# A causal convolution of four taps: diagonal matmuls on TensorE, or three passes of VectorE over a sum begun by ScalarE

**Profiler page.** One profiled execution on the slowest core, in us unless ns is written; L12 is line 12 of the kernel. 1 busy time (PEld: TensorE's weight loads), 2 busy tenths in 40 slices (PEclk: granted clock), 3 DMA queues, 4 the chain that ended last, 5 costly groups with the idle time before them and its releaser, 6 DMA issues.

```text
span 3160.8 us, 48516 instructions; the slowest of 8 cores (3143.3 to 3160.8 us)
## 1 busy us (share of the span) xinstructions
PE 2943.4 (93%) x15154; PEld 1379.3 (44%) x15154; DVE 1689.5 (53%) x3994; ACT 1052.8 (33%) x1744; POOL 774.7 (25%) x1378
## 2 busy tenths in 40 slices
PE   4679899979999999999999999999999999999996
PEld 2334444434444444444444444444444444444442
DVE  1344655463546656466455655466564664557436
ACT  3332332433332333324332343423333243322110
POOL 1332142413131141312231141411314122311001
PEclk8789999989999999999999999999999999999998
DMA  9348888965656566655665665664666556645642
GB/s 202 55 71 122 127 131 127 141 114 87 94 82 100 81 94 95 95 94 88 101 94 79 98 105 82 95 94 81 94 94 94 94 87 101 94 67 98 116 75 73
DMA packets 284369, 309.46 MB, mean 98 GB/s; under 512 B 12216, under 2 KB 275032, under 8 KB 284120
## 3 DMA queue, kind: packets, MB, share of 16 engines
q0 software_dynamic: 272512, 269.04, 57.7%
q1 hardware_dynamic: 11608, 37.31, 4.0%
HBM read 566.71 MB, written 8.65 MB: 182 GB/s over the span
## 4 chain that ended last, share of the span: by engine, by line
PE 75%; DVE 9%; issue 5%; DMA 5%; ACT 3%; POOL 1%; DVEq 0%; ACTq 0%; SPq 0%; POOLq 0%
PE PS L860 24%; PE PS L869 24%; PE PS L756 10%; PE PS L843 6%; PE PS L798 4%; PE PS L786 3%; DMA MR<-w_in 3%; DVE WS L1076 2%; DVE XF L1199 1%; PE PS L852 1%; DVE LST L1184 1%; DMA LNB<-ln_b 1%; DVE XF L1202 1%; PE PS L743 1%; ACT L913 1%
## 5 line engine op out<-in xcount | busy, mean ns | idle before, releaser
L869 PE MATMUL PS<-FR,H 128*128 128x512 bf16 x4096 | 929.6, 382 | 26.2 <-DVE XF L1221 20.9
L860 PE MATMUL PS<-XB,FR 128*128 128x512 bf16 x4096 | 919.4, 380 | 8.8 <-DVE XF L1221 3.6
L869 PEld LDWEIGHTS PS<-FR,H 128*128 128x128 bf16 x4096 | 396.9, 98 | 500.0 <-issue 45.9
L860 PEld LDWEIGHTS PS<-XB,FR 128*128 128x128 bf16 x4096 | 393.5, 98 | 474.6 <-issue 23.8
L756 PE MATMUL PS<-XB,MR 128*128 128x512 bf16 x2048 | 500.3, 394 | 32.8 <-DMA MR<-w_in 29.6
L1208 DVE TENSOR_TENSOR H<-H 128x512 bf16<-128x512 bf16 x512 | 214.2, 425 | 566.9 <-ACT H L998 562.5
L998 ACT ACTIVATE H<-PS 128x512 bf16<-128x512 f32 x512 | 291.4, 596 | 391.3 <-PE PS L860 390.5
L1221 DVE TENSOR_TENSOR XF<-XF,PS 128x512 f32<-128x512 f32 x384 | 258.5, 685 | 228.3 <-PE PS L869 227.0
L756 PEld LDWEIGHTS PS<-XB,MR 128*128 128x128 bf16 x2048 | 203.6, 101 | 284.1 <-issue 71.7
L612 POOL TENSOR_SCALAR DG<-IDENTB,WCVT 128x128 bf16<-128x128 bf16 x512 | 319.1, 636 | 0.2 <-issue 0.2
L900 ACT ACTIVATE XH<-XF 128x1024 bf16<-128x1024 f32 x112 | 118.3, 1056 | 552.7 <-DVE XF L1202 552.5
(11 more groups left out here) (124 smaller groups left out, 2443.7 us busy)
## 6 DMA issues: line engine op xcount, KB each, us to landing
FR<-w_ff POOLq DMA_DIRECT2D x144, 1024.0 KB, 9.9
MR<-w_in POOLq DMA_DIRECT2D x80, 1024.0 KB, 10.0
MR<-w_out POOLq DMA_DIRECT2D x32, 1024.0 KB, 10.1
LNG<-ln_g SPq DMA_DIRECT2D x19, 512.0 KB, 7.1
LNB<-ln_b SPq DMA_DIRECT2D x19, 512.0 KB, 8.5
XF<-x SPq DMA_DIRECT2D x16, 512.0 KB, 14.9
y<-XF SPq DMA_DIRECT2D x16, 512.0 KB, 2.7
WP<-w_pool POOLq DMA_DIRECT2D x4, 128.0 KB, 7.7
```

The costliest lines, as they stand in the source:

```text
L860: ins = e.matmul(ps[:, :], lhsT=W[:, k, (j % 4) * 128:(j % 4 + 1) * 128], rhs=XB[:, k, tok], start=k == 0, stop=k == 7)
L869: ins = e.matmul(ps[:, :], lhsT=H[:, j, p:p + 128], rhs=W[:, j, :], start=j == 0, stop=j == 7)
```

**Starting point.**

| | before |
|---|---|
| device time, median of 3 runs | 3171.53 us (lowest 3163.88, highest 3600.11) |
| profiled execution, its own time / span | 3161.88 us / 3160.8 us |
| spans of the 8 cores | 3143.3 to 3160.8 us |
| TensorE matmuls (PE) busy | 2943.4 us (93%), 15154 instructions |
| VectorE (DVE) busy | 1689.5 us (53%) |
| ScalarE (ACT) busy | 1052.8 us (33%) |
| GpSimd (POOL) busy | 774.7 us (25%), of it 319.1 us the diagonals of line 612 |
| chain that ended last | PE 75%, DVE 9%, issue 5%, DMA 5%, ACT 3%, POOL 1% |

**Task.**

```python
def causal_conv(x, w):                      # CONV_WIDTH = 4
    xp = jnp.pad(x, ((0, 0), (CONV_WIDTH - 1, 0), (0, 0)))
    y = w[0] * xp[:, 0:S]
    for j in range(1, CONV_WIDTH):
        y = y + w[j] * xp[:, j:j + S]
    return y

def hybrid_mixer(x, w_in, b_gate, w_conv, hn_g, w_pool, pool_scale, w_out):
    u = x @ w_in                            # q, k, v, gates, output gate, pooling columns
    qk = silu(causal_conv(u[..., OFF_Q:OFF_V], w_conv))
    ...                                     # chunkwise mLSTM on 4 heads of 128; trailing means on 4 groups of 128
    return concatenate([y_m, y_p], axis=-1) @ w_out

for l in range(4):
    mix = hybrid_mixer(x, ...)
    x = layer_norm(ALPHA * x + mix, ...)
    x = layer_norm(ALPHA * x + squared_relu_mlp(x, w_ff1, w_ff2), ...)   # 1024 -> 4096 -> 1024
```

**Change tried.** The `conv` step leaves TensorE and has no bank. ScalarE reads the projection's bank twice: once into `UQ` (bf16, unscaled), once into an f32 tile `CA`, scaled by the last tap's weight. VectorE then adds the other three taps in three dependent passes over `CA`, and ScalarE applies SiLU from `CA` in a step of its own. `CA` has two buffers; the second one is `WS`, the f32 tile of the pooling scan, so ScalarE waits for the scans of the segment before it writes there. GpSimd's diagonals and their tile `DG` go. The build-time model gets the new engines and durations, so the merged list is another one.

```diff
--- before.py
+++ after.py
@@ -52,7 +52,7 @@
     for t in range(8):
         if t + 1 < 8:
             w.append(Want("proj", l, s, t + 1, -1))
-        w.append(Want("conv", l, s, t, -1))
+        w += [Want("conv", l, s, t, -1), Want("silu", l, s, t, -1)]
     w += [Want("ktr", l, s, 0, -1), Want("v", l, s, 0, -1), Want("s", l, s, 0, -1)]
     for c in range(4):
         if c < 3:
@@ -94,9 +94,9 @@
     return w
 
 
-N_BANKS = {"gt2": 2, "oo": 2, "dc": 2, "gt0": 0, "hn": 0, "cast0": 0, "lns1": 0, "lna1": 0, "lns2": 0, "lna2": 0}
+N_BANKS = {"conv": 0, "silu": 0, "gt2": 2, "oo": 2, "dc": 2, "gt0": 0, "hn": 0, "cast0": 0, "lns1": 0, "lna1": 0, "lns2": 0, "lna2": 0}
 U = 0.2139
-PE_US = {"gate": 8 * U, "o": 8 * U, "pool": 8 * U, "proj": 8 * U, "v": 8 * U, "outp": 8 * U, "f1": 8 * U, "f2": 8 * U, "conv": 4 * U,
+PE_US = {"gate": 8 * U, "o": 8 * U, "pool": 8 * U, "proj": 8 * U, "v": 8 * U, "outp": 8 * U, "f1": 8 * U, "f2": 8 * U,
          "pmap": U, "gt1": 0.3, "gt2": 0.5, "gt3": 0.3, "ktr": 0.45, "s": 0.4, "oo": 1.1, "dc": 0.5, "ht": 0.45, "tr0": 0.9, "tr1": 0.9, "tr2": 0.9}
 SEM = 0.12
 
@@ -122,10 +122,12 @@
     if k == "pmap":
         return [("ACT", 0.7, ["PE"], 1)]
     if k == "proj":
-        return [("POOL", 2.9, [("conv", l, s, i - 2, "PE")] if i >= 2 else [], 0),
-                ("ACT", 0.6, ["PE"] + ([("conv", l, s, i - 2, "PE")] if i >= 2 else []), 1), ("POOL", 0.25, ["ACT"], 0)]
+        last = [("conv", l, s, i - 2, "DVE")] if i >= 2 else []
+        return [("POOL", 0.25, last, 0), ("ACT", 1.35, ["PE"] + last, 1), ("POOL", 0.25, ["ACT"], 0)]
     if k == "conv":
-        return [("ACT", 1.9 if i == 0 else 0.6, ["PE"], 1)]
+        return [("DVE", 2.15, [("proj", l, s, i, "ACT"), ("proj", l, s, i, "POOL")], 0)]
+    if k == "silu":
+        return [("ACT", 1.9 if i == 0 else 0.6, [("conv", l, s, i, "DVE")], 0)]
     if k == "ktr":
         return [("ACT", 0.6, ["PE"], 1)]
     if k == "v":
@@ -172,10 +174,8 @@
         return [("gt2", l, s, 0, "ACT")]
     if k == "pmap":
         return [("pool", l, s, i, "DVE")]
-    if k == "conv":
-        return [("proj", l, s, i, "ACT"), ("proj", l, s, i, "DG")]
     if k in ("ktr", "s"):
-        return [("conv", l, s, 7, "ACT")]
+        return [("silu", l, s, 7, "ACT")]
     if k == "oo":
         return [("s", l, s, i, "DVE"), ("v", l, s, i, "DVE"), ("dc", l, s, i - 1, "ACT") if i else ("gt2", l, s, 0, "ACT")]
     if k == "dc":
@@ -318,8 +318,6 @@
             mixer_done += 1
         for eng, us, deps, frees in parts(x):
             t = max([free[eng]] + [end[d if not isinstance(d, str) else key + (d,)] + SEM for d in deps])
-            if eng == "POOL" and x.kind == "proj" and us > 1:
-                end[key + ("DG",)] = t + us
             free[eng] = t + us
             end[key + (eng,)] = free[eng]
             if frees:
@@ -404,10 +402,10 @@
         LNB = sb("LNB", [128, D], F32)
         XH = [sb(f"XH{i}", [128, D], BF16) for i in range(2)]
         UQ = [sb(f"UQ{i}", [128, 516], BF16) for i in range(2)]
-        DG = [sb(f"DG{i}", [128, 4, 128], BF16) for i in range(2)]
         PB = [sb(f"PB{i}", [128, 528], BF16) for i in range(2)]
         WS = sb("WS", [128, 512], F32)
         G8 = WS[0:8, :]
+        CA = [sb("CA", [128, 512], F32)[:, :], WS[:, :]]
         DF = [sb(f"DF{i}", [128, 512], BF16) for i in range(2)]
         KTOK = [sb(f"KTOK{i}", [128, 4, 128], BF16) for i in range(2)]
         VP = [sb(f"VP{i}", [128, 4, 129], BF16) for i in range(2)]
@@ -477,7 +475,8 @@
         act_uq = sem("act_uq")
         pool_uqh = sem("pool_uqh")
         pool_halo = sem("pool_halo")
-        pool_dg = sem("pool_dg")
+        act_ca = sem("act_ca")
+        dve_cv = sem("dve_cv")
         act_silu = sem("act_silu")
         act_o = sem("act_o")
         act_pb = sem("act_pb")
@@ -597,20 +596,12 @@
                 elif kind == "proj":
                     t = i
                     n = g * 8 + t
-                    if t >= 2:
-                        done(q, "conv", l, s, t - 2)
-                    elif g:
-                        done(q, "conv", *prior(l, s), t + 6)
-                    q.wait_ge(params_made, 2)
+                    q.wait_ge(dve_cv, 3 * n - 3)
                     if s == 0:
                         e.memset(UQ[t % 2][:, 0:3], 0.0).then_inc(pool_uqh, 1)
                     else:
                         q.wait_ge(pool_halo, n - 8 + 1)
                         e.tensor_copy(out=UQ[t % 2][:, 0:3], in_=HALO[:, t, 0:3]).then_inc(pool_uqh, 1)
-                    for j in range(4):
-                        c = l * 32 + j * 8 + t
-                        ins = e.tensor_scalar(out=DG[t % 2][:, j, :], in0=IDENTB[:, :], scalar1=WCVT[:, c:c + 1], scalar2=None, op0=ALU.mult)
-                    ins.then_inc(pool_dg, 1)
                     q.wait_ge(act_uq, n + 1)
                     q.wait_ge(pool_uqh, n + 1)
                     e.tensor_copy(out=HALO[:, t, 0:3], in_=UQ[t % 2][:, 512:515]).then_inc(pool_halo, 1)
@@ -751,7 +742,7 @@
                         ps = bank(banks[0], act_pb, g * 4 + i + 1)
                     else:
                         W, h = use_m(g, "q" if i < 4 else "k"), i % 4
-                        ps = bank(banks[0], act_uq, g * 8 + i + 1)
+                        ps = bank(banks[0], act_ca, g * 8 + i + 1)
                     for k in range(8):
                         ins = e.matmul(ps[:, :], lhsT=W[:, k, h * 128:(h + 1) * 128], rhs=XB[:, k, tok], start=k == 0, stop=k == 7)
                     ins.then_inc(full[banks[0][0]], 1)
@@ -777,14 +768,6 @@
                     q.wait_ge(wp_landed, 16 * (l + 1))
                     q.wait_ge(dve_df, g * 4 + i + 1)
                     e.matmul(ps[:, :], lhsT=WP[0][:, i, :], rhs=DF[i % 2][:, :], start=True, stop=True).then_inc(full[banks[0][0]], 1)
-                elif kind == "conv":
-                    ps = bank(banks[0], act_silu, g * 8 + i + 1)
-                    q.wait_ge(pool_uqh, g * 8 + i + 1)
-                    q.wait_ge(act_uq, g * 8 + i + 1)
-                    q.wait_ge(pool_dg, g * 8 + i + 1)
-                    for j in range(4):
-                        ins = e.matmul(ps[:, :], lhsT=DG[i % 2][:, j, :], rhs=UQ[i % 2][:, j:j + 512], start=j == 0, stop=j == 3)
-                    ins.then_inc(full[banks[0][0]], 1)
                 elif kind == "ktr":
                     ps = bank(banks[0], act_ktok, g * 4 + i + 1)[:, 0:256].bitcast(BF16)
                     q.wait_ge(act_silu, g * 8 + 8)
@@ -907,6 +890,7 @@
                     ps = bank(banks[0])
                     q.wait_ge(dve_df, g * 4)
                     q.wait_ge(g8_stored, 16 * g)
+                    q.wait_ge(act_silu, g * 8)
                     e.activation(out=G8, in_=ps[0:8, 0:512], func=AF.Identity, bias=BG[0:8, l:l + 1]).then_inc(act_gate, 1)
                 elif kind == "gt0":
                     q.wait_ge(gf_landed, 16 * (g + 1))
@@ -945,20 +929,23 @@
                     e.activation(out=YP[:, i, :], in_=ps[:, :], func=AF.Identity, scale=PRM2T[:, c:c + 1]).then_inc(act_yp, 1)
                 elif kind == "proj":
                     n = g * 8 + i
+                    c = l * 32 + 24 + i
                     ps = bank(banks[0])
-                    if i >= 2:
-                        done(q, "conv", l, s, i - 2)
-                    elif g:
-                        done(q, "conv", *prior(l, s), i + 6)
+                    q.wait_ge(dve_cv, 3 * n - 3)
                     if n >= 2:
                         q.wait_ge(pool_halo, n - 1)
                     e.activation(out=UQ[i % 2][:, 3:515], in_=ps[:, :], func=AF.Identity).then_inc(act_uq, 1)
-                elif kind == "conv":
-                    ps = bank(banks[0])
+                    q.wait_ge(params_made, 2)
+                    q.wait_ge(act_silu, n - 1)
+                    q.wait_ge(dve_df, g * 4 + 4)
+                    e.activation(out=CA[i % 2], in_=ps[:, :], func=AF.Identity, scale=WCVT[:, c:c + 1]).then_inc(act_ca, 1)
+                elif kind == "silu":
+                    n = g * 8 + i
                     if g:
                         done(q, "oo", *prior(l, s), 3)
+                    q.wait_ge(dve_cv, 3 * n + 3)
                     dst = QT if i < 4 else KT
-                    e.activation(out=dst[:, i % 4, :], in_=ps[:, :], func=AF.Silu).then_inc(act_silu, 1)
+                    e.activation(out=dst[:, i % 4, :], in_=CA[i % 2], func=AF.Silu).then_inc(act_silu, 1)
                 elif kind == "ktr":
                     n = g * 4 + i
                     ps = bank(banks[0])[:, 0:256].bitcast(BF16).rearrange("p (h d) -> p h d", d=128)
@@ -1089,6 +1076,16 @@
                         e.tensor_tensor(out=DF[i % 2][:, 0:c0], in0=CS[:, 0:c0], in1=pb[:, 16:16 + c0], op=ALU.subtract).then_inc(dve_first, 1)
                     e.scalar_tensor_tensor(out=DF[i % 2][:, c0:512], in0=WS[:, c0:512], scalar=1.0 / win, in1=pb[:, 16 + c0:528],
```

(10 more changed lines are left out.)

**Effect.** Run time went up by 5.9%.

The kernel after takes 3362.92 us (median) against 3172.19: a ratio of 1.0591, 95% interval 1.0521 to 1.0661. In some executions, whatever the kernel, the cores of a die run at a lower granted clock and some per cent longer (3600.11 us in one of the kernel before); the medians hold these too, while the ratio is that of the others, 3356.6 against 3169.4 us (means). Its profiled execution took 3344.08 us. The forecast was 3072.

The account below looks back on a forecast made before the run. Mid-run the kernel was taken as bound by TensorE issuing matmuls, busy 392.19 of 400 us. About 3167 us, less 110 us of diagonal matmuls, plus 15 us of new waits, gave 3072 us, range 3045 to 3115.

Parts of the forecast that it names:

- 95 were to be gained: Whole run: 110 us taken off TensorE, less 15 us allowed for new waits.
- TensorE loses 0.86 us a tile, 110 us in all: TensorE's order: four diagonal matmuls a tile go, 0.86 us each tile, 110 us over 128 tiles.
- VectorE's passes take 0.682 us each, 262 us in all, and mostly fall into idle time: VectorE: three added passes a tile, 2.05 us a tile, lifting it from 57% to about two thirds busy mid-run.
- 15 us of new waits: Whole run: passes ahead of MLP evictions, and SiLU waiting for them, cost 15 us beyond three banks' slack.
- the longer tail of the passes: First segment, no MLP beside it: about 2.6 to 2.3 us a tile plus a longer tail, near nothing.
- The strongest way to the other side: VectorE's in-order queue: evictions behind convolutions make TensorE wait 1.4 us a tile beyond the saving; near 3240 us; slower 0.05.

**Why the prediction was wrong.**

**The main cause of the slower time is an order and not the work of the convolution: the build-time model, given new durations, merged a list in which the two layer norms take turns, and at most of these turns VectorE stands idle for the reload of the one pair of rows (scale and shift) that they share, 53 loads in place of 19, with TensorE waiting behind it.** With the rows loaded once and the list kept (every norm then uses the first one's rows), the kernel took 1.0020 times the kernel before, against 1.0591 with the loads: about 181 us. Put alone into the kernel before, 36 more loads took it to 1.0329. And the kernel before, with its diagonal matmuls, took 1.0961 in the new list, with no pass of VectorE at all.

The loads are not all of it. With the new convolution put into the list of the kernel before, 19 loads and every other step where it stood, the kernel still took 1.0233 times the kernel before: about 74 us lost where 95 were to be gained. There TensorE waited 105.8 us at the transposes of k, which need the SiLU of the segment's last tile. With four MLP steps of each segment moved ahead of that SiLU the kernel took 1.0077.

Point by point:

- *TensorE loses 0.86 us a tile, 110 us in all.* Right as a term: with the list of the kernel after held fixed, the passes took 3.4% less than the matmuls, about 117 us, in which some 17 us of waits for GpSimd's diagonals may have their share. In the list of before the same exchange took 2.3% more, so there other waits ate it and more.
- *VectorE's passes take 0.682 us each, 262 us in all, and mostly fall into idle time.* The size was low: 0.750 us, 288 us in all. It did not decide: with VectorE busy 63% of the span, the rows loaded once and SiLU one tile later, the kernel took 3106.86 us.
- *15 us of new waits.* This is the step that failed. It allowed for MLP evictions and SiLU behind the passes, with every other step where the trace of before showed it, and it set the longer tail of the passes at near nothing, for the first segment alone. The diff hands the planner other durations, so the whole order was new: VectorE's waits for the row loads alone went from 15.8 to 174.3 us, and TensorE's waits for the normed rows and the MLP evictions from 46 to 243 us. Even in the old order the term came to some 184 us (the 110 us that did not show and the 74 us lost), 105.8 of them the wait for the last tile's SiLU in every segment and some 50 the slower matmuls of the next point.
- *The remaining matmuls take what they took.* The sum has no term for them. Without the 110 us, TensorE's busy 2943.4 us of before leave an estimated 2833; it was busy 2883 us in the old list with the new convolution, 2855 with the rows loaded once and 2853 with SiLU one tile later, so 20 to 50 us more for the same matmuls, at mean granted clocks of 0.949, 0.959 and 0.962 against 0.973.
- *The strongest way to the other side: evictions queue behind each convolution, 3240 us.* The waits did appear at the evictions, but in the places traced behind row loads, not behind convolutions; the mechanism was the wrong one. Its sum does not fit its words either: 3240 us goes with 1.4 us of waits a tile in all, while 1.4 us more than the 0.86 saved would give 3167 + 179 = 3346 us. That this lies near the measured 3362.92 is luck.

Why the 110 us did not show even without the loads is in part argued. The mixer's way through the convolution grew: SiLU of a tile now waits for three dependent passes, and the next projection stands behind that SiLU in the stream, so the planner (that model) put one or two MLP steps beside most tiles. In the middle of the run a tile takes 5.18 us of TensorE's order in place of 2.59, and a segment 37 to 44 us from first copy to last SiLU in place of 26 to 32. MLP work used there would be missing later, where TensorE waits for the normed rows (71.8 us in place of 21.7). With SiLU one tile later that wait fell to 27.1 us and the time by about 66 us, to 0.9811 of the kernel before. That kernel has a third sum tile and a list that the planner merged anew, so the 66 us are the list's with that stream, not one wait's alone. Nor does the length of the way decide by itself: in the old list it was 28 to 35 us, and the kernel was slower than with the rows loaded once. Against the forecast, the kernel with SiLU one tile later has, in its profiled execution of 3112.0 us, 41 us more of TensorE's idle time than the kernel before and the 20 us of slower matmuls; the forecast had 15 us for both.

The model that merges the list saw no gain. Its own end time for TensorE is 3196.4 us with the list of before and 3207.2 with the list of after, idle 208.5 and 328.8 us of it. It has no price for a load of the rows, and what it foresaw, 11 us more, is near what the kernel took with the rows loaded once, 6 us more.

The evictions waited because they stood behind the norm in VectorE's order: full banks were evicted only after a norm application that had waited 5.66 and 6.94 us for its rows. The Trainium skill's page "Perfetto Trace Analysis", section "Tensor Engine Instruction (MATMUL, LD_WEIGHTS)", says that VectorE, ScalarE and GpSimd work strictly first in, first out. The trace agrees, with those two waits.

**What to carry to other kernels.**

Where an order is made at build time from a table of durations, a change of one step's cost is a change of the whole order: before a sum of durations is trusted, compare the two orders and the planner's own end times, and count what an order decides without the model knowing it, such as reloads of a shared tile. A planner that does not price a reload can make two users of one buffer take turns. And when work moves from a fast engine to a chain of passes on another, ask what stands behind its result in the stream, the last tile's above all, as well as whether the other engine has room.

**What the runs showed of the hardware.**

- TensorE paid twice for a wait. After waits of 5.67 and 5.93 us in the kernel after, 8 matmuls took 3.36 us to the next instruction's start at a granted clock of 0.50, the lower of its two levels of 1.2 and 2.4 GHz; a few us later it was 1.00 again. In the kernel before 8 matmuls took 1.73 us at a granted clock of 1.00. The windows of the two groups of 8 and of the stretch behind them (us, busy us and instructions by engine, granted clock, DMA share, GB/s):

```profile
2230.50:2233.80 3.30, 3.30 (x8) 1.11 (x9) 0.00 (x0) 0.38 (x1) 0.00 (x0) 0.50 0.73 180
2240.70:2244.00 3.30, 3.30 (x8) 1.12 (x9) 2.60 (x6) 1.31 (x2) 0.29 (x1) 0.50 0.80 281
2245.00:2253.00 8.00, 7.97 (x37) 3.63 (x37) 5.97 (x10) 2.08 (x2) 0.88 (x2) 1.00 0.24 65
```

  The Trainium skill's page "TensorE: Matmul & The Clock Gate", section "Wait — 56ns, not 53.3ns?", gives 426.7 and 215.7 ns from start to start at 512 columns at the two levels; the trace agrees, with 3.36/8 = 0.42 us and 1.73/8 = 0.216 us.
- A pass over 128x512 that multiplies a bf16 tile by a column and adds an f32 tile from SBUF took 0.750 us; the same operation with the f32 tile as its first operand, a bf16 second one and a bf16 result had taken 0.682 us in the kernel before.
- The row loads of the kernel after, 512 KB each, landed in 5.7 and 7.2 us (medians), long beside the 2.6 us of VectorE's two passes that use them.
